# ScalarE multiplies the attention probabilities by the inverse row sums; the expert weights get two more slots

## Chip, cores and metric

One core of a Trainium2 chip runs the whole program. The metric is the device time of one execution in microseconds (us). A core has the matrix engine TensorE (PE in the profile), VectorE (DVE), ScalarE (ACT), GpSimd (POOL), and SyncE (SP), which here only issues transfers from HBM to SBUF. The engines run their own instruction lists in order and meet through semaphores.

## What is computed

Two transformer blocks over 256 tokens of width 1024, in f32. The first block is run as two layers. Each layer mixes tokens with three kinds of attention (four latent heads, four differential heads, eight window heads), then cross attention of four heads over a memory of 256 rows, then a feed-forward part. The second block has eight grouped-query heads beside a recurrence (rwkv) and a pooling branch, and ends in 16 experts of which each picks 32 tokens. All heads have a softmax; the differential ones subtract a second map:

```python
        s = s - slopes[None, None, :, None, None] * dist[:, None, None]
        p = jax.nn.softmax(s, axis=-1)
        a = p[:, 0] - lam * p[:, 1]
        return jnp.einsum('bhqs,bshd->bqhd', a.astype(v.dtype), v)
```

The experts read by far the most weights (192 units of 1 MB each, of some 355):

```python
    xg = jax.vmap(lambda hb, ib: hb[ib])(h, idx)
    hid = jax.nn.silu(jnp.einsum('becd,edf->becf', xg, w_gate)) * jnp.einsum('becd,edf->becf', xg, w_up)
    y = jnp.einsum('becf,efd->becd', hid, w_down) * vals[..., None].astype(h.dtype)
```

## The kernel before

**Attention.** Every engine walks the same list of steps `t` (`attention_steps`); at step `t`, head `t` is scored, head `t-2` is transposed, head `t-3` is multiplied with its values. In a layer the list HEAD_ITEMS has 20 entries: four latent heads ("mla"), eight entries for the four differential heads (maps m = 0 and m = 1 of each), eight window heads ("swa"). Cross attention (X_ITEMS) has 4 entries, the second block's GQA_ITEMS 8. Differential, window and grouped-query heads are scored in pairs, at even `t`.

At a step the engines do the following.

- TensorE (`attention_pe`): scores into one of two PSUM banks of `both_tiles` (L1034), for a pair into both; some unrelated weight products that fill the time (L199, L967, "memory"); the values of head `t-3` (L1162, L1178, L1188); the transposition of head `t-2` (L1129), which waits for the semaphore `probs_scaled`. Transposed probabilities and values share the two banks of `act_tiles`, so each must have been copied out before the second next is made.
- VectorE (`attention_dve`): `softmax_max_dve` copies the scores of head `t` out of PSUM (L1052 with distance, L1054 without; this frees the bank), finds the row maximum (L1056) and negates it (L1064, or L1060 and L1062 for window heads). Then `softmax_scale_dve` works on head `t-1`: inverse of the row sums (L1094), for the map m = 1 times lambda (L1097), two multiplications of 128x256 (L1100), and for m = 1 the subtraction of the two maps (L1109). Last comes side work, such as copying finished memory products (L990).
- ScalarE (`attention_act`): exponentials of head `t` in two halves with their row sums (L1077; a window head has a small one for its sink before, L1075), then side work, then the copy of the values of head `t-3` (L1250, L1252 or L1255) and of the transposed probabilities of head `t-2` (L1259).

Nothing reorders these lists. What ScalarE is given is done in this order, and each wait holds all that stands behind it.

The side work of ScalarE is a square root near the end of the heads of a layer (step 20), and much more in the second block (`second_act`): gates (L2774, L2796), keys (L2832, L2833, L2842), logarithm and decays (L2816 to L2824), with table loads between.

**Weights.** All weights come in one stream of 1 MB units, issued by SyncE in a fixed order. The layers use 8 slots in turn; the second block's dense part uses the ring of 5 (`dense_unit`), each issue waiting for `slots_free`. The 192 expert units use 21 slots: 13 at the top of the arena, the 5 of the ring, 3 in parameter and constant tiles. Of them 14 are filled early (EARLY_SLOTS), as the recurrence and the branches leave their memory (`recurrence_left`, `branches_left`), 5 as the ring comes free, 2 more without a wait; from then on the unit `s` waits for `expert_slots_used`. TensorE takes the slots in turn and waits at each for its load semaphore.

Of the kernel before, what the change touches and what calls it, by code (L numbers as in the profile page):

```python
# [21 lines left out]
NB = S // P  # L22
# [10 lines left out]
EARLY_SLOTS = 14  # L33
EXPERT_SLOTS = TOP_SLOTS + RING_SLOTS + 3
# [52 lines left out]
GATE_UNITS = 12  # L87
ROUTER_ROWS = (0, 0, 0, E_N)
# [87 lines left out]
class Weights:  # L176
# [6 lines left out]
    def start(self, base, slots, loaded, free):  # L183

        self.n, self.base = 0, base
# [31 lines left out]
class Program:  # L217
    def __init__(self, nc, ctx, io):
# [8 lines left out]
                   *(f"expert_slot_loaded_{s}" for s in range(EXPERT_SLOTS)),  # L227
# [4 lines left out]
        self.expert_slot_loaded = [self.sem(f"expert_slot_loaded_{s}") for s in range(EXPERT_SLOTS)]  # L232
# [20 lines left out]
        self.expert_slots = (top[7:10] + ends + [top[0], top[1], top[5], top[12], halves, top[11]] + [top[4], top[6], top[10]]  # L253
# [830 lines left out]

def softmax_scale_dve(p, dve, i, item):
# [4 lines left out]
    pr = p.pr[i % 4]  # L1090
# [1168 lines left out]
def second_pe(p, pe, w):  # L2259
    w.start(16 * DEPTH * LAYER_UNITS // SLOTS, p.ring_slots, p.slot_loaded, p.slots_free)  # L2260
# [245 lines left out]
    w.start(0, p.expert_slots, p.expert_slot_loaded, p.expert_slots_used)  # L2506
# [1168 lines left out]
```

## Time and profile before

| | us |
|---|---|
| median of 3 runs | 1803.08 (1802.34 to 1803.63) |
| the profiled execution | 1804.25 |
| its span | 1802.5 |
| TensorE busy | 1627.3 (90%) |
| VectorE busy | 784.2 (44%) |
| ScalarE busy | 373.5 (21%) |

The program falls into stretches: layer 0 up to about 465 us (its heads from 75 to 137, cross attention from 205 to 235), layer 1 in the same way some 462 us later, the second block's attention from 987 to 1062, its recurrence to 1267, the branches to 1344, router and selection to 1358, and the experts to the end. The page gives shares over the whole span. What an edit is worth is read in its own stretch: the busy time by stretch tells which engine has room, the timeline gives each instruction's start and length and how long its engine stood idle before it and for whom, and the chain of waits goes back from the last instruction. A matmul's length overlaps with the next one's, so TensorE's steps are read from start to start.

### The profile page before, as it was taken

The numbers are of one execution on the slowest core, as the hardware profiler recorded it, in microseconds if no ns is written. First come the engines' busy times: TensorE is split into PE (matmuls) and PEld (weight loads), VectorE is DVE, ScalarE is ACT, GpSimd is POOL, SyncE is SP. The second block draws the span as 40 slices with busy tenths as digits, with TensorE's granted clock in tenths as the row PEclk, the third lists the DMA queues.
The fourth block names the chain that finished last, engine by engine and source line by source line (L and its number), as shares of the span: only waits on it lengthen the run. The fifth ranks groups of instructions, "written<-read, shape, count | busy, mean of one in ns | idle before, by whom it ended". The sixth has DMA issues, their size and how long they took to land.

```text
span 1802.5 us, 26083 instructions
## 1 busy us (share of the span) xinstructions
PE 1627.3 (90%) x10862; PEld 1098.7 (61%) x10862; DVE 784.2 (44%) x1514; ACT 373.5 (21%) x953; POOL 2.2 (0%) x6
## 2 busy tenths in 40 slices
PE   8999999999999999999999999999999667667666
PEld 5867878884587787888558778888854101102011
DVE  3596567655539755765655583131421000000001
ACT  4253131110415412211021651111221000000001
POOL 0000000000000000000000000000000000000000
PEclk9999999999999999999999999999999866877766
DMA  9324335435542242543444231111788999999997
GB/s 388 118 71 145 136 118 203 182 146 188 219 145 75 105 167 77 197 187 146 187 164 147 87 116 51 49 59 63 303 323 325 421 421 421 421 421 420 421 420 321
DMA packets 55664, 386.35 MB, mean 214 GB/s; under 512 B 6272, under 2 KB 6784, under 8 KB 10752
## 3 DMA queue, kind: packets, MB, share of 16 engines
q1 hardware_dynamic: 53568, 375.15, 52.8%
q10 hardware_dynamic: 1984, 9.57, 1.4%
q8 instruction: 87, 1.43, 0.3%
q14 instruction: 25, 0.20, 0.0%
HBM read 383.65 MB, written 1.05 MB: 213 GB/s over the span
## 4 chain that ended last, share of the span: by engine, by line
PE 68%; DMA 22%; DVE 6%; ACT 2%; issue 1%; SPq 0%; PEldq 0%; DVEq 0%; PEld 0%; ACTq 0%
PE ps L199 49%; DMA arena<-in_stream 13%; DMA ring<-in_stream 6%; PE ps L2216 3%; DMA const<-in_stream 3%; PE ps L2197 3%; PE ps L1513 2%; PE ps L1034 2%; DVE small L1056 1%; PE ps L203 1%; DVE arena L1052 1%; PE ps L688 1%; PE ps L2357 1%; DVE arena L1100 1%; PE ps L1188 1%
## 5 line engine op out<-in xcount | busy, mean ns | idle before, releaser
L199 PE MATMUL ps<-arena 128*128 128x256 f32 (+4 forms) x2476 | 572.2, 498 | 77.3 <-DMA arena<-in_stream 71.9
L199 PEld LDWEIGHTS ps<-arena 128*128 128x128 f32 (+1 forms) x2476 | 324.2, 169 | 283.0 <-DMA arena<-in_stream 162.1
L199 PE MATMUL ps<-ring,arena 128*128 128x256 f32 (+5 forms) x1186 | 336.6, 526 | 39.3 <-DMA ring<-in_stream 34.4
L199 PE MATMUL ps<-arena,ring 128*128 128x256 f32 (+1 forms) x1228 | 284.2, 378 | 0.0
L199 PEld LDWEIGHTS ps<-ring,arena 128*128 128x128 f32 (+1 forms) x1186 | 177.6, 174 | 172.4 <-issue 76.4
L199 PEld LDWEIGHTS ps<-arena,ring 128*128 128x128 f32 x1228 | 221.1, 191 | 37.2 <-issue 9.9
L2527 PE MATMUL ps<-arena 128*32 128x512 f32 x230 | 153.7, 772 | 0.0
L2734 DVE TENSOR_TENSOR arena<-arena,ps 128x512 f32<-128x512 f32 x8 | 5.5, 687 | 250.5 <-PE ps L2527 250.5
L2749 DVE TENSOR_TENSOR x<-x,ps 128x512 f32<-128x512 f32 (+1 forms) x18 | 11.3, 628 | 139.3 <-PE ps L2629 139.3
L1077 ACT ACTIVATE arena<-arena,small 128x256 f32<-128x256 f32 x112 | 55.7, 498 | 76.0 <-DVE small L1064 76.0
L2527 PE MATMUL ps<-ring,arena 128*32 128x512 f32 x84 | 60.0, 816 | 0.0
L1660 ACT ACTIVATE arena<-arena 128x512 f32<-128x512 f32 x20 | 12.6, 630 | 179.4 <-DVE arena L1716 179.4
L1034 PE MATMUL ps<-arena 64*128 64x256 f32 (+3 forms) x256 | 46.8, 392 | 1.9 <-DVE arena L1052 1.3
L1690 DVE TENSOR_TENSOR arena<-ring,arena 128x1024 f32<-128x1024 f32 x38 | 45.4, 1221 | 2.1
L1056 DVE TENSOR_REDUCE small<-arena 128x2 f32<-128x512 f32 x56 | 38.4, 686 | 1.9
L1034 PEld LDWEIGHTS ps<-arena 64*128 64x128 f32 (+3 forms) x256 | 32.6, 187 | 10.0 <-issue 4.1
L1513 PE MATMUL ps<-arena 128*128 128x256 f32 x128 | 38.1, 379 | 0.0
L2216 PEld LDWEIGHTS ps<-arena 64*64 64x64 f32 x1152 | 34.4, 135 | 3.3 <-issue 3.3
L199 PE MATMUL ps<-par,arena 128*32 128x512 f32 x90 | 26.7, 823 | 10.0 <-DMA const<-in_stream 5.8
L2216 PE MATMUL ps<-arena 64*64 64x32 f32 x1152 | 35.5, 219 | 0.0
L1100 DVE TENSOR_SCALAR arena<-arena,small 128x256 f32<-128x256 f32 x112 | 34.5, 350 | 2.0
L1129 PE MATMUL ps<-const,arena 128*128 128x128 f32 x192 | 29.9, 279 | 4.6 <-ACT arena L1255 4.1
(431 smaller groups left out, 1887.1 us busy)
## 6 DMA issues: line engine op xcount, KB each, us to landing
arena<-in_stream SPq DMA_DIRECT2D x168, 1024.0 KB, 24.9
ring<-in_stream SPq DMA_DIRECT2D x160, 1024.0 KB, 6.4
par<-in_stream SPq DMA_DIRECT2D x9, 1024.0 KB, 26.7
const<-in_stream SPq DMA_DIRECT2D x9, 1024.0 KB, 27.0
par<-in_layer_par ACTq DMA_DIRECT2D x3, 1664.0 KB, 8.2
par<-in_stream SPq DMA_DIRECT2D x9, 512.0 KB, 24.2
const<-in_stream SPq DMA_DIRECT2D x9, 512.0 KB, 24.6
arena<-in_mem ACTq DMA_DIRECT2D x2, 1024.0 KB, 10.7
```

The source lines that it names most:

```text
L199: ins = self.pe.e.matmul(out, lhsT, rhs, start=start, stop=stop)
L203: return self._tell(self.pe.e.transpose(out, in_, identity))
L1034: ins = pe.e.matmul(bank[:, b * S:(b + 1) * S], a, k, start=j == 0, stop=j == len(parts) - 1)
L1056: dve.e.tensor_reduce(mx, sc, AX, ALU.max).then_inc(dve.step(), 1)
L1077: ins = act.e.activation(p.pr[i % 4][:, b, :], p.sc[i % 4][:, b, :], ACT.Exp, bias=nm[:, b:b + 1], scale=SCALE[kind], accum_out=sums[:, b: ...
L1100: ins = dve.e.tensor_scalar(pr[:, b, :], pr[:, b, :], sums[:, b:b + 1], None, ALU.mult)
L1129: ins = pe.e.transpose(bank[:, o:o + P], src[:, b, kb * P:(kb + 1) * P], p.c("ident"))
L1513: ins = (pe.e.matmul if end and last else w.mm)(out, left[:, k, :], right[:, k, :], start=k == 0, stop=end)
L1690: dve.e.tensor_tensor(t[n], a, b, ALU.subtract).then_inc(dve.event("weight_sums"), 1)
L2197: ins = pe.e.matmul(bank[r, o, :], a, b, start=j == 0, stop=j == len(ts) - 1)
L2216: ins = pe.e.matmul(bank[r, o, :].rearrange("p (g s) -> p g s", s=1 << n), left[r, o, :], rhs)
L2527: ins = (pe.e.matmul if e == GE - 1 else w.mm)(bank[r, :], src[:, k, r], slot_columns(u, e * 512, 512), start=k == 0, stop=k == KC - 1)
```

## The change

ScalarE gets a new function, `softmax_scale_act`. At step `t`, behind the exponentials of head `t`, it multiplies the two halves of head `t-1` by the inverse row sums. VectorE keeps the inverse (and lambda), and signals it as `row_shares`. For the map m = 1 the subtraction on VectorE waits for `second_scaled`, a signal that ScalarE gives.

The list of expert slots gets two more, `spare`, at its front: 23 slots, 16 of them early. The two first expert units go there, issued after the dense units 18 and 20. The SBUF memory is that of the scratch for dynamic DMA, which is set to 512 bytes. To stay within the number of semaphores, the spare slots and the ring slots use the load semaphores of the layers' slots on, with their own base counts (`bases`).

```diff
-EARLY_SLOTS = 14
-EXPERT_SLOTS = TOP_SLOTS + RING_SLOTS + 3
+EARLY_SLOTS = 16
+SPARE_SLOTS = 2
+EXPERT_SLOTS = SPARE_SLOTS + TOP_SLOTS + RING_SLOTS + 3
...
+SPARE_AFTER = (18, 20)
...
-        self.pe.e.wait_ge(self.loaded[s], self.base + 16 * len(slot_parts(self.slots[s])) * (r + 1))
+        self.pe.e.wait_ge(self.loaded[s], self.bases[s] + 16 * len(slot_parts(self.slots[s])) * (r + 1))
...
+def softmax_scale_act(p, act, i, item):
+
+    kind, h, m = item
+    act.e.wait_ge(p.sem("row_shares"), i + 1)
+    sums = p.sums[:, 4 * (i % 8):4 * (i % 8) + 4]
+    for b in range(NB):
+        ins = act.e.activation(p.pr[i % 4][:, b, :], p.pr[i % 4][:, b, :], ACT.Copy, scale=sums[:, b:b + 1])
+        if b < NB - 1:
+            ins.then_inc(act.step(), 1)
+        elif kind == "diff" and m == 1:
+            ins.then_inc(act.event("second_scaled"), 1)
+        else:
+            ins.then_inc(act.event("probs_scaled"), 1)
...
-    dve.e.reciprocal(sums[:, 0:2], sums[:, 0:2]).then_inc(dve.step(), 1)
-    dve.e.wait_ge(dve.steps, dve.n)
     if kind == "diff" and m == 1:
-        dve.e.tensor_scalar(sums[:, 0:2], sums[:, 0:2], p.lam[:, 0:1], None, ALU.mult).then_inc(dve.step(), 1)
+        dve.e.reciprocal(sums[:, 0:2], sums[:, 0:2]).then_inc(dve.step(), 1)
         dve.e.wait_ge(dve.steps, dve.n)
-    for b in range(NB):
-        ins = dve.e.tensor_scalar(pr[:, b, :], pr[:, b, :], sums[:, b:b + 1], None, ALU.mult)
-        if kind == "diff" and m == 1 or b < NB - 1:
-            ins.then_inc(dve.step(), 1)
-        else:
-            ins.then_inc(dve.event("probs_scaled"), 1)
+        dve.e.tensor_scalar(sums[:, 0:2], sums[:, 0:2], p.lam[:, 0:1], None, ALU.mult).then_inc(dve.event("row_shares"), 1)
+    else:
+        dve.e.reciprocal(sums[:, 0:2], sums[:, 0:2]).then_inc(dve.event("row_shares"), 1)
     if kind == "diff" and m == 1:
 
+        dve.e.wait_ge(p.sem("second_scaled"), h + 1)
         dve.e.wait_ge(p.sem("probs_scaled"), i)
-        dve.e.wait_ge(dve.steps, dve.n)
-        dve.e.tensor_tensor(p.pr[(i - 1) % 4], p.pr[(i - 1) % 4], pr, ALU.subtract).then_inc(dve.event("probs_scaled"), 1)
+        dve.e.tensor_tensor(p.pr[(i - 1) % 4], p.pr[(i - 1) % 4], p.pr[i % 4], ALU.subtract).then_inc(dve.event("probs_scaled"), 1)
...
             softmax_exp_act(p, act, n0 + scored, items[scored])
+        if 1 <= t <= len(items):
+            softmax_scale_act(p, act, n0 + t - 1, items[t - 1])
         beside(t)
...
             for v in range(BLOCK2_UNITS - RING_SLOTS):
                 dense_unit(v)
+                if v in SPARE_AFTER:
+                    expert_unit(SPARE_AFTER.index(v))
...
-    nc = bacc.Bacc("TRN2", target_bir_lowering=False, num_devices=1)
+    nc = bacc.Bacc("TRN2", target_bir_lowering=False, num_devices=1, dynamic_dma_scratch_size=512)
```

How the instructions stand, in the words of the compiled program; `small` holds maxima and row sums, `arena` scores, probabilities and their copies, `ps` is PSUM. ScalarE, differential heads of layer 0, before: exponentials of one map, a copy out of PSUM, exponentials of the next, a copy.

```order
L1077 ACTIVATE arena,small<-arena,small 128x256 [waits layer_0_probs_scaled,layer_0_max_found]
L1077 ACTIVATE arena,small<-arena,small 128x256
L1250 ACTIVATE arena<-ps 128x2x64 [waits act_tile_full]
L1077 ACTIVATE arena,small<-arena,small 128x256 [waits layer_0_probs_scaled,layer_0_max_found]
L1077 ACTIVATE arena,small<-arena,small 128x256
L1259 ACTIVATE arena<-ps 128x512 [waits act_tile_full]
L1075 ACTIVATE small<-small,par 128x2 [waits layer_0_probs_scaled,layer_0_max_found]
```

ScalarE, the same place, now:

```order
L1087 ACTIVATE arena,small<-arena,small 128x256 [waits layer_0_probs_scaled,layer_0_max_found]
L1087 ACTIVATE arena,small<-arena,small 128x256
L1101 ACTIVATE arena<-arena,small 128x256 [waits layer_0_row_shares]
L1101 ACTIVATE arena<-arena,small 128x256
L1271 ACTIVATE arena<-ps 128x2x64 [waits act_tile_full]
L1087 ACTIVATE arena,small<-arena,small 128x256 [waits layer_0_probs_scaled,layer_0_max_found]
L1087 ACTIVATE arena,small<-arena,small 128x256
L1101 ACTIVATE arena<-arena,small 128x256 [waits layer_0_row_shares]
L1101 ACTIVATE arena<-arena,small 128x256
L1280 ACTIVATE arena<-ps 128x512 [waits act_tile_full]
```

The two halves of the earlier map's multiplication (L1101) stand between the exponentials and the copy, and wait for `row_shares`.

VectorE, the end of a map m = 1 and the start of the next head, before:

```order
L1094 RECIPROCAL small<-small 128x2 [waits layer_0_probs_made]
L1097 TENSOR_SCALAR small<-small 128x2 [waits dve_steps]
L1100 TENSOR_SCALAR arena<-arena,small 128x256 [waits dve_steps]
L1100 TENSOR_SCALAR arena<-arena,small 128x256
L1109 TENSOR_TENSOR arena<-arena 128x512 [waits dve_steps,layer_0_probs_scaled]
L1052 SCALAR_TENSOR_TENSOR arena<-arena,ps 128x512 [waits layer_0_probs_made,both_tile_full]
L1056 TENSOR_REDUCE small<-arena 128x2 [waits both_tile_drained]
L1064 TENSOR_SCALAR small<-small 128x2 [waits dve_steps]
```

VectorE, the same place, now:

```order
L1119 RECIPROCAL small<-small 128x2 [waits layer_0_probs_made]
L1121 TENSOR_SCALAR small<-small 128x2 [waits dve_steps]
L1128 TENSOR_TENSOR arena<-arena 128x512 [waits layer_0_probs_scaled,layer_0_second_scaled]
L1062 SCALAR_TENSOR_TENSOR arena<-arena,ps 128x512 [waits layer_0_probs_made,both_tile_full]
L1066 TENSOR_REDUCE small<-arena 128x2 [waits both_tile_drained]
L1074 TENSOR_SCALAR small<-small 128x2 [waits dve_steps]
```

The two multiplications (L1100) are gone; the subtraction, now L1128, waits for `second_scaled`, and the next head's scores are copied behind it.

SyncE, from the last constants to the first expert units of the arena, before:

```order
L3419 DMA const<-in_const 128x2624
L3426 DMA ring<-in_stream 128x2048 [waits slots_free] x30
L3434 DMA arena<-in_stream 128x2048 [waits recurrence_left]
L3434 DMA arena<-in_stream 128x2048 x2
L3426 DMA ring<-in_stream 128x2048 [waits slots_free]
```

SyncE, the same place, now:

```order
L3440 DMA const<-in_const 128x2624
L3447 DMA ring<-in_stream 128x2048 [waits slots_free] x19
L3455 DMA spare<-in_stream 128x2048
L3447 DMA ring<-in_stream 128x2048 [waits slots_free] x2
L3455 DMA spare<-in_stream 128x2048
L3447 DMA ring<-in_stream 128x2048 [waits slots_free] x9
L3455 DMA arena<-in_stream 128x2048 [waits recurrence_left]
L3455 DMA arena<-in_stream 128x2048 x2
```

Two transfers to `spare` stand among the 30 dense units and wait for nothing of their own. The three into the arena still come behind `recurrence_left`; they hold the units 2 to 4 instead of 0 to 2.

## Rows read from the trace of the kernel before

**Rows 1.** The page, part 1: busy us, share of span, instructions.

```profile
PE 1627.3 (90%) x10862; PEld 1098.7 (61%) x10862; DVE 784.2 (44%) x1514; ACT 373.5 (21%) x953; POOL 2.2 (0%) x6
```

**Rows 2.** TensorE's waits, 60 to 1340 us: total, times, longest.

```profile
PE ps L1188 <- ACT arena L1259: 4.8, 4, 1.6
```

**Rows 3.** Busy time by stretch: heads stage, layer 0 (columns in rows 10).

```profile
76.00:136.00 60.00, 56.85 (x334) 42.74 (x333) 54.38 (x151) 33.80 (x114) 0.00 (x0) 1.00 0.21 71
```

**Rows 4.** Timeline, heads, layer 0: start, us, engine, line, op, [idle before].

```profile
84.49 1.13 PE L1034 MATMUL ps<-arena 32*128 32x256 f32 x8
...
98.72 0.51 ACT L1077 ACTIVATE arena<-arena,small 128x256 f32<-128x256 f32 x1 [0.66 <-DVE small L1064]
...
99.05 0.62 DVE L1100 TENSOR_SCALAR arena<-arena,small 128x256 f32<-128x256 f32 x2
...
99.72 0.26 ACT L1250 ACTIVATE arena<-ps 128x128 f32<-128x128 f32 x1
99.77 0.69 DVE L1109 TENSOR_TENSOR arena<-arena 128x512 f32<-128x512 f32 x1
100.38 0.68 DVE L1052 SCALAR_TENSOR_TENSOR arena<-arena,ps 128x512 f32<-128x512 f32 x1
...
102.02 0.51 ACT L1077 ACTIVATE arena<-arena,small 128x256 f32<-128x256 f32 x1 [2.04 <-DVE small L1064]
...
107.30 0.76 PEld L1034 LDWEIGHTS ps<-arena 64*128 64x128 f32 x8 [0.84 <-DVE arena L1052]
...
114.21 0.30 ACT L1075 ACTIVATE small<-small,par 128x2 f32<-128x2 f32 x1 [2.13 <-DVE small L1062]
...
126.47 1.13 PE L1034 MATMUL ps<-arena 64*128 64x256 f32 x8
```

**Rows 5.** L2832 by source: ns min/median/max, first and last start.

```profile
L2832 ACT ACTIVATE arena<-arena,par x4: 492/492/495, 1010.3 to 1012.7; 128x256 f32<-128x256 f32 x4
```

**Rows 6.** Timeline, latent heads: exponentials of head 1, first transposition.

```profile
79.75 0.51 ACT L1077 ACTIVATE arena<-arena,small 128x256 f32<-128x256 f32 x1 [1.07 <-DVE small L1064]
...
81.14 0.58 PEld L1129 LDWEIGHTS ps<-const,arena 128*128 128x128 f32 x4
```

**Rows 7.** Timeline, end of the heads stage, layer 0.

```profile
133.49 0.57 ACT L1259 ACTIVATE arena<-ps 128x512 f32<-128x512 f32 x1
...
134.09 1.28 ACT L1881 ACT_TABLE_LOAD   x1
...
135.59 0.36 ACT L1255 ACTIVATE arena<-ps 128x256 f32<-128x256 f32 x1
...
136.28 0.57 PEld L1129 LDWEIGHTS ps<-const,arena 128*128 128x128 f32 x4
```

**Rows 8.** Timeline, cross attention, layer 0, last head.

```profile
229.23 0.58 ACT L1259 ACTIVATE arena<-ps 128x512 f32<-128x512 f32 x1
...
229.87 1.99 PE L1188 MATMUL ps<-arena 128*128 128x256 f32 x8 [1.64 <-ACT arena L1259]
```

**Rows 9.** Timeline, second block's attention: TensorE after its waits.

```profile
1010.47 1.61 PE L2319 MATMUL ps<-arena,par 64*128 64x256 f32 x4 [1.51 <-ACT arena L1259]
...
1045.36 1.08 PE L1162 MATMUL ps<-arena 128*64 128x256 f32 x8 [1.50 <-ACT arena L1259]
...
1052.24 0.63 PE L1129 MATMUL ps<-const,arena 128*128 128x128 f32 x4 [1.76 <-ACT arena L1255]
```

**Rows 10.** Busy time by stretch, three stretches; one piece of the chain.

```profile
core 0: us, PE busy (x) PEld busy (x) DVE busy (x) ACT busy (x) POOL busy (x), PEclk, DMA share, GB/s
1055.00:1095.00 40.00, 39.26 (x502) 33.65 (x501) 26.92 (x42) 7.30 (x14) 0.00 (x0) 1.00 0.21 77
1340.00:1362.00 22.00, 18.13 (x113) 12.79 (x112) 10.12 (x31) 7.99 (x18) 0.00 (x0) 0.84 0.44 169
1362.00:1792.00 430.00, 301.06 (x1760) 66.17 (x1763) 26.48 (x54) 24.70 (x53) 0.00 (x0) 0.77 1.01 417
...
1740.29 51.52 DMA arena<-in_stream x2
```

More of the change, by code:

```diff
@@ L181, in __init__, with start @@
         self.owed = 0
-    def start(self, base, slots, loaded, free):
-        self.n, self.base = 0, base
+    def start(self, bases, slots, loaded, free):
+        self.n, self.bases = 0, bases
         self.slots, self.loaded, self.free = slots, loaded, free
@@ L226, in __init__ @@
                    *(f"slot_loaded_{s}" for s in range(SLOTS)),
-                   *(f"expert_slot_loaded_{s}" for s in range(EXPERT_SLOTS)),
+                   *(f"expert_slot_loaded_{s}" for s in range(EXPERT_SLOTS - SPARE_SLOTS - RING_SLOTS)),
                    *(f"{ring}_tile_{what}" for ring in ("act", "dve", "both", "gate") for what in ("full", "drained")))
@@ L231, in __init__ @@
         ring = self.sb("ring", RING_SLOTS * UNIT)
-        self.expert_slot_loaded = [self.sem(f"expert_slot_loaded_{s}") for s in range(EXPERT_SLOTS)]
+        own = [self.sem(f"expert_slot_loaded_{s}") for s in range(EXPERT_SLOTS - SPARE_SLOTS - RING_SLOTS)]
+        rest = EARLY_SLOTS - SPARE_SLOTS
+        self.expert_slot_loaded = (self.slot_loaded[RING_SLOTS:RING_SLOTS + SPARE_SLOTS] + own[:rest]
+                                   + self.slot_loaded[:RING_SLOTS] + own[rest:])
+        layers, second = DEPTH * 16 * LAYER_UNITS // SLOTS, 16 * BLOCK2_UNITS // RING_SLOTS
+        self.expert_slot_base = ([layers] * SPARE_SLOTS + [0] * rest + [layers + second] * RING_SLOTS
+                                 + [0] * (len(own) - rest))
         self.expert_slots_used = self.sem("expert_slots_used")
@@ L251, in __init__ @@
         ends = [self.par[:, par_w - UNIT:par_w], self.const[:, CONST_W - UNIT:CONST_W]]
-        self.expert_slots = (top[7:10] + ends + [top[0], top[1], top[5], top[12], halves, top[11]] + [top[4], top[6], top[10]]
+        spare = self.sb("spare", SPARE_SLOTS * UNIT)
+        spares = [spare[:, j * UNIT:(j + 1) * UNIT] for j in range(SPARE_SLOTS)]
+        self.expert_slots = (spares + top[7:10] + ends + [top[0], top[1], top[5], top[12], halves, top[11]] + [top[4], top[6], top[10]]
                              + self.ring_slots + top[2:4])
@@ L1089, in softmax_scale_dve @@
     sums = p.sums[:, 4 * (i % 8):4 * (i % 8) + 4]
-    pr = p.pr[i % 4]
     if kind == "swa":
@@ L2259, in second_pe @@
 def second_pe(p, pe, w):
-    w.start(16 * DEPTH * LAYER_UNITS // SLOTS, p.ring_slots, p.slot_loaded, p.slots_free)
+    w.start([16 * DEPTH * LAYER_UNITS // SLOTS] * RING_SLOTS, p.ring_slots, p.slot_loaded, p.slots_free)
     ready = token_rows(p, DEPTH)
@@ L2505, in second_pe @@
     w.flush()
-    w.start(0, p.expert_slots, p.expert_slot_loaded, p.expert_slots_used)
+    w.start(p.expert_slot_base, p.expert_slots, p.expert_slot_loaded, p.expert_slots_used)
     pe.e.wait_ge(p.sem("expert_rows"), 1)
@@ L3356, in _ @@
                 p.stage = f"layer_{l}"
-                w.start(l * (16 * LAYER_UNITS // SLOTS), p.slots, p.slot_loaded, p.slots_free)
+                w.start([l * (16 * LAYER_UNITS // SLOTS)] * SLOTS, p.slots, p.slot_loaded, p.slots_free)
                 layer_pe(p, pe, w, l)
@@ L3438, in _ @@
                 dense_unit(v)
+                if v in SPARE_AFTER:
+                    expert_unit(SPARE_AFTER.index(v))
             e.wait_ge(p.sem("recurrence_left"), 1)
-            for s in range(3):
+            for s in range(SPARE_SLOTS, SPARE_SLOTS + 3):
                 expert_unit(s)
             dense_unit(BLOCK2_UNITS - RING_SLOTS)
-            at = 3
+            at = SPARE_SLOTS + 3
             for n, slots in enumerate(BRANCHES_LEFT):
```

## The prediction

> **What bounds the kernel now.** The page's first part comes first: TensorE is busy 90% of the span [rows 1]. That is an average over two regimes, so the next view is the busy time by stretch. From 1362 us to 1792 us the DMA share is 1.01 at 417 GB/s, and the chain of waits there is one weight transfer behind the other [rows 10]: transfers set the expert stage. Ahead of it TensorE sets the time, and whatever it waits for is added to the end. The list of TensorE's waits from 60 us to 1340 us holds no DMA; the largest waits are for ScalarE's copies, led by 4.8 us at L1188 [rows 2]. So the question for the first half of the change is one of order: which of ScalarE and VectorE is late when TensorE asks?
>
> In the heads stage of a layer (76 us to 136 us) TensorE is busy 56.85 us of 60, VectorE 54.38 and ScalarE 33.80 [rows 3]. Read alone, this asks for work to be moved from VectorE to ScalarE. But TensorE lacks only 3.15 us there, which is the most that relief can return per layer, and ScalarE stands in the middle of a dependency loop: its free time is waiting for VectorE's maxima, and cannot be filled with work that must be done before the next copy.
>
> **The price of a division on ScalarE.** The nearest row is L2832: ACTIVATE, 128x256 f32, SBUF to SBUF, one scale per partition, 492 ns. It alternates with L2833 of the same shape, four times each, and its four starts lie between 1010.3 and 1012.7: 0.80 us for each two instructions [rows 5]. So a head's two divisions hold ScalarE 0.80 us and are complete 0.89 us after they start (0.40 + 0.49). Bounds: 0.6 us from below, since ScalarE's copy of twice the width takes 0.57 [rows 7] and each half costs at least half of it, and 0.98 from above, without overlap. I take 0.80, the row with the same shape and operands. On VectorE the two take 0.62 us [rows 4]; 56 heads have them (20 + 4 in each of two layers, 8 in the second block).
>
> The Trainium skill, page "ScalarE: Activation LUTs", section "Rules for kernel authors", speaks against the move: multiplications belong on VectorE. If simply every head paid the difference of the engines, 56 x (0.80 - 0.62) = 10.1 us would be added; by the loops below it is 14.1 us, since the order counts, not the sum.
>
> **Heads stage, differential heads (four pairs).** The second map of a pair needs its division before VectorE's subtraction L1109. Before, VectorE does all of this by itself. Now ScalarE runs the next head's exponentials first, then the division, and VectorE stands still until then, with the next head's maximum, the next bank's release and so TensorE's next scores queued behind it. Once filled, this closes a loop over two heads, with durations of [rows 4]: exponentials of the odd head 1.00 (98.72 to 99.72), division of the even head 0.80, copy of the transposed probabilities 0.49 (0.57 less overlap [rows 7]), exponentials of the next even head 1.00, division of the odd head 0.89, hand-over 0.04, subtraction until the next instruction 0.61 (99.77 to 100.38), maximum until the exponentials 1.64 (100.38 to 102.02). The sum is 6.47 us. Before, four pairs took 107.30 - 84.49 = 22.81 us, 5.70 each. After: a first pair of 5.8 while the loop fills, three of 6.47, and 0.6 for a memory copy of VectorE that falls into it once: 25.8 us. **+3.0 us per layer.** If the copy of the transposed probabilities slips beside the loop, it closes over TensorE's scores at about 6.13 us, and the term is +1.7.
>
> **Latent heads (four).** The first transposition started at 81.14. The exponentials of head 1 start at 79.75; 1.00 + 0.89 + 0.07 later is 81.71 [rows 6]. **+0.56 us.**
>
> **Window heads (eight).** Four score groups from 107.30 to 126.47, 6.4 us apart [rows 4]. ScalarE's work for two heads becomes 2 x (0.20 + 1.00 + 0.80 + 0.49) + 0.3 = 5.3 us (0.20 is the sink's exponential, 0.30 less overlap [rows 4]), under TensorE's own pace of about 5.9. VectorE is relieved, ScalarE is just not the bound, but it enters this stretch late. I take **+0.3 us**, from -1.0 to +1.0.
>
> **The end of the stage.** After the last exponentials, one more division stands ahead of the copy at 133.49 and one ahead of the table load at 134.09. The copy L1255 that frees the bank for the last transposition (136.28) started 1.50 after 134.09. New: 133.49 + 0.80 + 0.49 + 0.80 + 1.50 + 0.36 + 0.07 = 137.51. **+1.2 us** [rows 7].
>
> One layer: 0.56 + 3.0 + 0.3 + 1.2 = 5.1 us, from 2.6 (loop at 6.13, window heads -1.0, end +0.8) to 6.5. Two layers: **+10.1 us**.
>
> **Cross attention.** ScalarE runs the last head's exponentials, then a copy of values, then at 229.23 the copy of probabilities, for which TensorE waits 1.64 us at L1188 [rows 8]. The division of the head before is put ahead of both copies: +0.80, once in each of two layers, **+1.6 us**. VectorE's smaller load is worth nothing here, since nobody waits for it.
>
> **Second block.** ScalarE carries gates and decays beside these heads. At 1010.47 TensorE already waits 1.51 us for ScalarE's copy; at 1045.36 it waits 1.50 us; at 1052.24 it waits 1.76 us [rows 9]. One division comes ahead of the first, another ahead of the second, a third ahead of the last, and from each point on TensorE works without a gap: 3 x 0.80 = **+2.4 us**. The other five find ScalarE waiting for TensorE. If TensorE's own delay covers part, +0.8 remains.
>
> **The two expert slots.** SyncE's queue now issues two units after dense units 18 and 20; nothing in it waits in front of them. They fall near 1062 us to 1095 us, where the DMA share is 0.21 [rows 10], and the ring of five weights ahead covers one 2.5 us transfer: no cost. At 1340 us to 1362 us the share is 0.44: all slots are full and transfers rest until the experts free one. With 23 slots, two of the units moved after 1362 us are already there. 430 us x 417 GB/s is 179.3 MB, 171 units of 1.0486 MB, 2.51 us each: **-5.0 us**, the end of the last transfer (1791.81) and all behind it move by this. What shifts the start of the experts shifts the rest, so both halves add up. The smaller DMA scratch has no row; no queue of the page is one of GpSimd's. I take nothing for it; the near bound is that the two units gain nothing.
>
> **Sum.** 10.1 + 1.6 + 2.4 - 5.0 = +9.1 us. The profiled execution took 1804.25 us with a span of 1802.5; the median of the three runs is 1803.08, 1.2 below it. The sum is made on the profile, 1813.4, and read against the median: **1812.2 us**. Its own range: low 2 x 2.6 + 1.6 + 0.8 - 5.0 = +2.6 (1805.7), high 2 x 6.5 + 1.6 + 2.4 - 3 = +14 (1817).
>
> **Rivals.** (A) Relief, faster: VectorE is the bound of the heads and the division hides as the change's name says. For it: VectorE's 54.38 of 60 us, and the chain through L1052 and L1100. It decides if the two-head loop closes under the present 5.70 us, which needs the subtraction not to wait for the exponentials. Then TensorE's 3.15 us per layer come back, nothing is lost elsewhere: -6.3 - 5.0, 1791.8 us. The Trainium skill, page "Perfetto Trace Analysis", section "Optimizing Scalar/DVE Operations", points this way: with DVE saturated, offloading to Scalar may make sense. Against it: the loop above. Chance 0.12. (B) A draw: the window heads return 2 us per layer, the loop closes at 6.13, one term of the second block shows: 2 x 0.9 + 1.6 + 0.8 - 5.0 = -0.8, about 1802.3. Chance 0.14. (C) The slots bring nothing, because the last transfer is ruled by slot releases in the expert stage and not by the amount: +14.1, 1817.2 us. Against it is the share of 1.01 throughout. Chance 0.08. My forecast has 0.66.
>
> **Numbers.** About 0.2% (3.6 us) is what a measurement of this kernel can tell from no change: 1799.5 to 1806.7. Slower: most of the forecast and C, 0.72. Within: B and the forecast's low edge, 0.15. Faster: A and a little of B, 0.13. The range 1801.5 to 1817.5 holds the forecast, B and C, and leaves out A.
>
> **What would show it.** In the profile after: two divisions of 0.49 us, 0.40 apart, behind each pair of exponentials on ScalarE; the subtraction on VectorE idle 1.9 to 2.2 us before it, for ScalarE; score groups of the differential heads 6.1 to 6.5 us apart; the waits at L1188 and at the three places of the second block 0.8 us longer or that much later; the DMA's last landing behind the experts' start by 5 us less. It would be wrong if VectorE does not wait at the subtraction, or if score groups stay under 5.8 us.

## The result and the profile after

The changed kernel takes **1815.18 us** (median of four runs, 1812.87 to 1816.19), where the kernel before takes 1803.11 (1802.34 to 1803.63). The ratio is 1.0065, with a 95% interval of 1.0049 to 1.0081: slower by 12.1 us, or 0.65% by the ratio. The execution that was profiled took 1812.87 us with a span of 1811.1, so between the two profiles the distance is 8.6 us. The table places it. A stretch of heads runs from a layer's first scores to its first cross scores. "Second block" is the start of its first scores, counted from zero; "rest" is all that follows.

| us, in the profiles | before | after | difference |
|---|---|---|---|
| heads, layer 0 | 129.95 | 134.70 | +4.75 |
| cross attention 0 to heads 1 | 332.05 | 334.20 | +2.15 |
| heads, layer 1 | 129.87 | 134.72 | +4.85 |
| cross attention 1 to second block | 320.52 | 321.30 | +0.78 |
| start of the second block | 987.26 | 999.93 | +12.67 |
| rest | 815.24 | 811.17 | -4.07 |
| span | 1802.5 | 1811.1 | +8.6 |

The page's first part, to be read against [rows 1]:

```profile
PE 1623.4 (90%) x10862; PEld 1098.2 (61%) x10862; DVE 751.8 (42%) x1402; ACT 416.1 (23%) x1065; POOL 2.1 (0%) x6
```

VectorE lost 112 instructions and 32.4 us of work, ScalarE gained 112 and 42.6 us. The move was made, and it didn't pay. Busy time by stretch, of the heads of layer 0 (against [rows 3]) and of the expert stage (against [rows 10]):

```profile
76.00:136.00 60.00, 55.28 (x314) 40.37 (x313) 41.12 (x107) 43.38 (x140) 0.00 (x0) 1.00 0.20 71
...
1376.00:1801.00 425.00, 294.20 (x1759) 66.44 (x1756) 26.40 (x54) 24.68 (x53) 0.00 (x0) 0.78 1.01 417
```

In the same 60 us VectorE is relieved from 54.38 to 41.12 us, and yet TensorE does less: 55.28 against 56.85. The expert stage streams as before, with a share of 1.01 at 417 GB/s.

TensorE's waits, 60 to 1350 us (who waited for whom: total, times, longest), against [rows 2]:

```profile
PE ps L1207 <- ACT arena L1280: 6.3, 4, 2.4
PE ps L1197 <- ACT arena L1280: 5.8, 8, 1.1
PE ps L1181 <- ACT arena L1280: 5.7, 4, 2.3
PE ps L201 <- ACT arena L414: 3.7, 4, 0.9
PE ps L1148 <- ACT arena L1276: 3.4, 5, 2.6
PE ps L2340 <- ACT arena L1280: 2.3, 1, 2.3
```

Lines have moved: L1207 was L1188, and L1280 (ScalarE's copy of transposed probabilities) was L1259. Five of the six are waits for one of the attention's copies by ScalarE, which now stand behind a division; before, the three largest were 4.8, 4.1 and 3.9 us. The new division is L1101. Timeline of one turn of the loop in the differential heads (start, us, engine, line, operation, [idle before]):

```profile
97.91 0.51 ACT L1087 ACTIVATE arena<-arena,small 128x256 f32<-128x256 f32 x1 [2.02 <-DVE small L1074]
...
98.90 0.89 ACT L1101 ACTIVATE arena<-arena,small 128x256 f32<-128x256 f32 x2
...
99.70 0.57 ACT L1280 ACTIVATE arena<-ps 128x512 f32<-128x512 f32 x1
...
100.18 0.50 ACT L1087 ACTIVATE arena<-arena,small 128x256 f32<-128x256 f32 x1
...
101.16 0.90 ACT L1101 ACTIVATE arena<-arena,small 128x256 f32<-128x256 f32 x2
...
102.09 0.69 DVE L1128 TENSOR_TENSOR arena<-arena 128x512 f32<-128x512 f32 x1 [1.92 <-ACT arena L1101]
102.69 0.68 DVE L1062 SCALAR_TENSOR_TENSOR arena<-arena,ps 128x512 f32<-128x512 f32 x1
...
104.33 0.51 ACT L1087 ACTIVATE arena<-arena,small 128x256 f32<-128x256 f32 x1 [2.12 <-DVE small L1074]
```

Both idle times belong to one loop. ScalarE's is hardly new (2.04 us before, [rows 4]); VectorE's is: before, it had no such wait at the subtraction. VectorE stands still for 1.92 us until the second map is divided, and ScalarE then stands still for 2.12 us until VectorE, late, has the next maximum. The turn takes 104.33 - 97.91 = 6.42 us; between score groups, the four pairs take 25.51 us where they took 22.84.

Cross attention, TensorE's last wait in layer 0 and in layer 1, and what the engine did right after it in layer 0 (busy time by stretch, columns as in [rows 10]):

```profile
235.55 2.99 PE L1207 MATMUL ps<-arena 128*128 128x256 f32 x8 [2.43 <-ACT arena L1280]
...
704.47 1.99 PE L1207 MATMUL ps<-arena 128*128 128x256 f32 x8 [2.43 <-ACT arena L1280]
```

```profile
235.00:237.00 2.00, 1.45 (x5) 1.26 (x6) 1.87 (x3) 1.29 (x4) 0.00 (x0) 0.85 0.03 8
237.00:239.00 2.00, 2.00 (x8) 1.56 (x6) 0.57 (x1) 0.42 (x1) 0.00 (x0) 0.50 0.00 0
239.00:241.00 2.00, 1.31 (x6) 0.84 (x5) 0.94 (x2) 0.78 (x2) 0.00 (x0) 0.80 0.00 0
```

The wait grew from 1.64 [rows 8] to 2.43 us in both layers, by the 0.79 of a division. In layer 0 the granted clock then fell to 0.50, the 1.2 GHz level (0.50 over 237 to 239 us), and the same eight matmuls took 2.99 us instead of 1.99; in layer 1 it stayed at 1.00. The three places of the second block, against [rows 9]:

```profile
1023.94 1.19 PE L2340 MATMUL ps<-arena,par 64*128 64x256 f32 x4 [2.31 <-ACT arena L1280]
...
1059.61 1.08 PE L1181 MATMUL ps<-arena 128*64 128x256 f32 x8 [2.30 <-ACT arena L1280]
...
1067.30 0.63 PE L1148 MATMUL ps<-const,arena 128*128 128x128 f32 x4 [2.56 <-ACT arena L1276]
```

Each wait is longer by 0.80 us (1.51, 1.50 and 1.76 before).

### The profile page after: what moved, and what is told of

It is laid out like the page before. It is cut to its first block, busy times and chain, and to the rows that moved or that the text cites. A ratio compares the mean times of both kernels' runs of the same rounds, so it can differ in the third digit from the quotient of the medians.

```text
span 1811.1 us, 26082 instructions
## 1 busy us (share of the span) xinstructions
PE 1623.4 (90%) x10862; PEld 1098.2 (61%) x10862; DVE 751.8 (42%) x1402; ACT 416.1 (23%) x1065; POOL 2.1 (0%) x6
## 4 chain that ended last, share of the span: by engine, by line
PE 68%; DMA 21%; ACT 6%; DVE 3%; issue 1%; SPq 0%; DVEq 0%; ACTq 0%
PE ps L201 49%; DMA arena<-in_stream 11%; DMA ring<-in_stream 10%; PE ps L2237 3%; PE ps L2218 3%; PE ps L1534 2%; PE ps L1044 2%; ACT arena L1087 2%; ACT arena L1101 1%; PE ps L205 1%; PE ps L698 1%; PE ps L2378 1%; DVE small L1066 1%; PE ps L1207 1%; PE ps L1148 1%
## 5 line engine op out<-in xcount | busy, mean ns | idle before, releaser
L201 PE MATMUL ps<-arena 128*128 128x256 f32 (+4 forms) x2396 | 555.5, 489 | 75.0 <-DMA arena<-in_stream 69.7
L201 PE MATMUL ps<-ring,arena 128*128 128x256 f32 (+4 forms) x1132 | 326.8, 518 | 29.9 <-DMA ring<-in_stream 25.4
L2548 PE MATMUL ps<-arena 128*32 128x512 f32 x208 | 140.0, 778 | 0.0
L1087 ACT ACTIVATE arena<-arena,small 128x256 f32<-128x256 f32 x112 | 55.7, 499 | 64.2 <-DVE small L1074 64.2
L2548 PE MATMUL ps<-ring,arena 128*32 128x512 f32 x80 | 53.2, 772 | 0.0
L1101 ACT ACTIVATE arena<-arena,small 128x256 f32<-128x256 f32 x112 | 50.1, 495 | 0.1
L201 PE MATMUL ps<-spare,arena 128*32 128x512 f32 (+1 forms) x124 | 23.6, 679 | 12.5 <-DMA spare<-in_stream 12.5
```

What stands on the lines that cost most here:

```text
L201: ins = self.pe.e.matmul(out, lhsT, rhs, start=start, stop=stop)
L1087: ins = act.e.activation(p.pr[i % 4][:, b, :], p.sc[i % 4][:, b, :], ACT.Exp, bias=nm[:, b:b + 1], scale=SCALE[kind], accum_out=sums[:, b: ...
L1101: ins = act.e.activation(p.pr[i % 4][:, b, :], p.pr[i % 4][:, b, :], ACT.Copy, scale=sums[:, b:b + 1])
L2548: ins = (pe.e.matmul if e == GE - 1 else w.mm)(bank[r, :], src[:, k, r], slot_columns(u, e * 512, 512), start=k == 0, stop=k == KC - 1)
```

## The experiments

The theory: the heads and the slots are two separate effects, about +14 and -5 us. The first comes from ScalarE's in-order list, in which the division of the second map closes a loop with VectorE's subtraction. The rivals: a flat price of every division on ScalarE, wherever it stands; VectorE's relief as a gain that something else hides; slots that bring nothing.

Most kernels differ from the changed one in one rule. Where `on_act` is false, VectorE multiplies, as it did before:

```diff
+def on_act(i, item):
+    kind, h, m = item
+    return RULE
...
 def softmax_scale_act(p, act, i, item):
+    if not on_act(i, item):
+        return
```

To keep the signals of both dividing engines in order, an engine whose predecessor in the list was the other one waits for `probs_scaled` first; the counts that are waited for follow the rule. Results, all against the kernel before on the same chip:

| kernel | median us (range, runs) | ratio to before, 95% interval | heads 0 / 1 | second block | rest |
|---|---|---|---|---|---|
| e1_slots_only | 1799.21 (1797.49 to 1801.13, 11) | 0.998, 0.9971 to 0.9989 | 129.96 / 129.85 | 987.62 | 809.98 |
| e5_one_slot | 1800.89 (1799.49 to 1802.38, 10) | 0.9984, 0.9975 to 0.9994 | 129.97 / 129.88 | 987.76 | 811.64 |
| e2_divide_only | 1820.92 (1818.0 to 1822.5, 4) | 1.0104, 1.0088 to 1.0119 | 134.71 / 134.71 | 999.66 | 816.44 |
| e3_second_map_dve | 1808.04 (1804.85 to 1810.47, 10) | 1.0027, 1.0018 to 1.0037 | 131.34 / 131.34 | 995.45 | 812.75 |
| e6_only_second_map | 1806.18 (1803.76 to 1807.71, 10) | 1.0018, 1.0008 to 1.0027 | 133.64 / 133.65 | 995.41 | 810.09 |
| e4_ahead | 1812.17 (1811.63 to 1814.53, 4) | 1.0056, 1.0041 to 1.0072 | 131.92 / 131.92 | 997.33 | 812.47 |
| e9_not_cross | 1811.88 (1811.12 to 1812.4, 5) | 1.0046, 1.0032 to 1.006 | 134.75 / 134.72 | 996.86 | 813.64 |
| e8_later_stages | 1806.11 (1803.09 to 1808.23, 10) | 1.0016, 1.0006 to 1.0025 | 129.98 / 129.87 | 991.10 | 812.30 |
| e7_window_even | 1797.3 (1796.04 to 1797.88, 6) | 0.9966, 0.9954 to 0.9978 | 129.36 / 129.27 | 986.99 | 807.11 |

### Each half alone

```diff
 # e1_slots_only
+    return False
 # e5_one_slot: the same, and
-EARLY_SLOTS = 16
-SPARE_SLOTS = 2
+EARLY_SLOTS = 15
+SPARE_SLOTS = 1
-SPARE_AFTER = (18, 20)
+SPARE_AFTER = (18,)
 # e2_divide_only: all divisions on ScalarE, and
-EARLY_SLOTS = 16
-SPARE_SLOTS = 2
+EARLY_SLOTS = 14
+SPARE_SLOTS = 0
-SPARE_AFTER = (18, 20)
+SPARE_AFTER = ()
```

e2_divide_only also drops the buffer `spare` and goes back to the larger DMA scratch.

e1_slots_only: 

> The kernel after with all divisions back on VectorE; only the two expert slots and the small DMA scratch remain. Slot theory: two transfers of 2.51 us are gone from the saturated stretch, so about 5.0 us under the kernel before, 1798.1; the heads stage of layer 0 (first scores to first scores of cross attention, 129.95 us in the trace before) unchanged within 0.2. Rival (the two slots bring nothing, the end is ruled by slot releases): 1803.1. Rival (the measured 12.1 us over before against 8.6 between the two profiles comes from the slots): over 1798.1, with the gain of single runs spread.

e5_one_slot: 

> All divisions on VectorE, one spare slot instead of two. Slot theory: half of two slots' gain; the stretch from the second block's first scores to the end 815.24 before, 809.98 with two slots, so about 812.6 with one. Rival (the gain comes from the small DMA scratch or the order of slots, not from the number of units already there): 810.0.

e2_divide_only: 

> The kernel before with all divisions on ScalarE and no more slots or scratch change. If the halves add up, the time is that of after plus the slots' 5.0: about 1820, 17 us over before by the medians, or 14 us by the terms of the prediction. Heads stage of layer 0 about 134.7 us as after. Rival (the halves overlap, since a later start of the experts costs less than its length): under 1817.

With the slots alone the heads stay where they were, and the whole gain lies in the rest: 809.98 against 815.24 is -5.3 us. Between the changed kernel and e2_divide_only the slots are again worth 5.3 (816.44 against 811.17). By the medians they are worth 3.6 (1799.21 against 1802.83, where I had expected 5.0) and 5.7. The timeline of SyncE's queue in e1_slots_only shows both slots filled long before the experts begin, at the places that the prediction named, and refilled as soon as the experts have used them:

```profile
1062.56 0.43 SPq L3498 DMA_DIRECT2D spare<-in_stream  x1
...
1095.83 0.43 SPq L3498 DMA_DIRECT2D spare<-in_stream  x1
...
1361.05 1.98 SPq L3498 DMA_DIRECT2D spare<-in_stream  x2
```

The second block starts where it did (987.62 against 987.26), and what follows is shorter. The rival in which the slots bring nothing falls. But not all of the 5.3 us are transfers. The experts' first matmuls, before and in e1_slots_only, and the last weight transfer of the chain in e1_slots_only:

```profile
1357.96 1.13 PE L2559 MATMUL ps<-arena 128*128 128x128 f32 x8 [0.79 <-issue]
```

```profile
1358.74 1.13 PE L2623 MATMUL ps<-arena 128*128 128x128 f32 x8 [0.79 <-issue]
...
1761.13 27.24 DMA arena<-in_stream
```

From the experts' start to the last landing it was 1791.81 - 1357.96 = 433.85 us before ([rows 10]) and 433.96 in e2_divide_only; with one slot it is 432.11, with two 429.63, and 429.21 in the changed kernel. So the first slot takes 1.7 us off the transfers and the second 2.5 (a unit takes 2.51), and the two together 4.2 to 4.8. What lies behind the last landing took 10.7 us before and 9.2 in e1_slots_only, with the granted clock at 0.50 from 1792 to 1796 us before and at 1.00 from 1788 to 1792 us here; why the clock differs there stays open.

e5_one_slot, with -3.6 in the rest, fits neither the 812.6 of half the gain nor the rival's 810.0: of its 3.6 us 1.7 are transfers, 1.2 lie ahead of the experts and 0.7 behind the last landing. Since the transfers shrink with the number of slots, the rival in which only the small scratch or the order of the slots brings the gain falls; a kernel with the small scratch and no slot was not run, so the scratch by itself is not shown to cost or bring nothing.

The divisions alone cost 1816.1 - 1802.5 = 13.6 us between the profiles and 18.1 between the medians. The halves add up to -3.6 + 18.1 = +14.5 between medians, where the change has +12.1, and to -4.9 + 13.6 = +8.7 between profiles, where it has +8.6.

### Which division costs

```diff
 # e3_second_map_dve
+    return not (kind == "diff" and m == 1)
 # e6_only_second_map
+    return kind == "diff" and m == 1
```

e3_second_map_dve: 

> The kernel after, but the second map of each differential head (8 of 56 entries) is divided on VectorE again, ahead of its subtraction. Loop theory: VectorE no longer stands still behind the next exponentials, the two-head loop of 6.4 us is gone, score groups of differential heads are 5.2 to 5.7 us apart, the heads stage falls by about 4 us per layer, 1815.2 - 8 = about 1807. Price theory (every entry on ScalarE costs the difference of the engines, 0.18 us): 8 entries bring 1.4 us, 1813.8.

e6_only_second_map: 

> ScalarE divides only the second map of each differential pair (four per layer); VectorE divides all else; both extra slots stay. Counterpart of e7_window_even, where ScalarE divided only first maps there. Theory one, the stretch that the second map's division adds is closed through VectorE: exponentials of the next even head 1.00, division 0.89, hand-over 0.04, subtraction 0.61, maximum until the odd head's exponentials 1.64, and then the step from odd to even head, 2.04, as VectorE alone set it before: 6.22 us per pair, against 5.70: three or four pairs, about +1.6 to +2 us per layer, heads at 131.5 to 132, and 1799.2 + 3.5 = 1802.7. Theory two, only both divisions together fill the loop: taking the first map's 0.80 out of the sum of 6.47 leaves 5.67, no more than before: heads at 130, and about 1799.2, as with the slots alone. If the second map carried the whole price, heads would stand at 134 or more, 1807.

Four divisions of twenty in a layer go back to VectorE in e3_second_map_dve, and 3.4 of the 4.8 us of the heads go with them (I had expected about 4). e6_only_second_map is the mirror: those four alone on ScalarE give +3.7 us (133.64 against 129.96). Its four pairs take 25.48 us, as in the changed kernel (25.51; before 22.84). So four divisions of a layer's twenty carry most of the term, and a flat price per division falls. My own arithmetic fell too: I expected +1.6 to +2 per layer here, and 1802.7 us, where the median is 1806.18. A turn in e6_only_second_map, where L1123 is ScalarE's division, L1151 VectorE's and L1171 the subtraction:

```profile
98.05 0.51 ACT L1087 ACTIVATE arena<-arena,small 128x256 f32<-128x256 f32 x1 [2.02 <-DVE small L1074]
98.12 0.62 DVE L1151 TENSOR_SCALAR arena<-arena,small 128x256 f32<-128x256 f32 x2
...
100.29 0.51 ACT L1087 ACTIVATE arena<-arena,small 128x256 f32<-128x256 f32 x1 [0.67 <-DVE small L1074]
...
101.29 0.89 ACT L1123 ACTIVATE arena<-arena,small 128x256 f32<-128x256 f32 x2
...
102.21 0.69 DVE L1171 TENSOR_TENSOR arena<-arena 128x512 f32<-128x512 f32 x1 [1.63 <-ACT arena L1123]
...
104.46 0.51 ACT L1087 ACTIVATE arena<-arena,small 128x256 f32<-128x256 f32 x1 [2.12 <-DVE small L1074]
```

The turn is 6.41 us. From 100.29 to 104.46 it is the old sum: exponentials, division, hand-over, subtraction, maximum, 4.17 us. The other part, 98.05 to 100.29, is 2.24 us where I had put 2.04. That was the wrong number: the 2.04 of [rows 4] is how long ScalarE stood idle before 102.02, and the step itself was 104.25 - 102.02 = 2.23 us already in the kernel before:

```profile
104.25 0.51 ACT L1077 ACTIVATE arena<-arena,small 128x256 f32<-128x256 f32 x1 [0.66 <-DVE small L1064]
```

With 2.23 in its place the expected sum is 6.41, as measured; the theory behind it holds, and the one by which only both divisions together fill the loop (heads at 130) falls. In the changed kernel this part is 100.18 - 97.91 = 2.27, filled by ScalarE (exponentials, division, copy); here it is filled by VectorE (division, then the next maximum), with 0.67 us of room on ScalarE. Two paths of the same length lie side by side, so taking the first map's division off ScalarE gives nothing back.

Where the heads of layer 0 spend their time, from the first scores of one kind to those of the next (layer 1 agrees within 0.1 us):

| us, layer 0 | latent | differential | window | end of the stage |
|---|---|---|---|---|
| before | 9.62 | 22.84 | 19.14 | 78.35 |
| changed kernel | 10.03 | 25.51 | 19.75 | 79.41 |
| e3_second_map_dve | 10.03 | 23.14 | 18.75 | 79.42 |
| e6_only_second_map | 9.62 | 25.48 | 20.18 | 78.36 |
| e7_window_even | 9.61 | 23.14 | 18.33 | 78.28 |

The fourth second map is divided when the first window heads are already scored, so its price falls into the next column: in e6_only_second_map that first window group takes 6.85 us instead of 5.81, which is the 1.04 that the pairs lack of +3.7. Without this late entry the window heads are shorter than before by 0.4 us in e3_second_map_dve. So there VectorE's relief is a gain, which the late entry hides in the changed kernel.

In e3_second_map_dve the second map stays with VectorE (L1151), and the subtraction (L1159) follows without a wait:

```profile
100.28 0.61 DVE L1151 TENSOR_SCALAR arena<-arena,small 128x256 f32<-128x256 f32 x2
...
101.00 0.69 DVE L1159 TENSOR_TENSOR arena<-arena 128x512 f32<-128x512 f32 x1
101.61 0.68 DVE L1062 SCALAR_TENSOR_TENSOR arena<-arena,ps 128x512 f32<-128x512 f32 x1
```

### The order alone

```diff
 # e4_ahead, in attention_act at step t
+        ahead = 1 <= t <= len(items) and items[t - 1][0] == "diff" and items[t - 1][2] == 1
+        if ahead:
+            softmax_scale_act(p, act, n0 + t - 1, items[t - 1])
         if scored is not None:
             softmax_exp_act(p, act, n0 + scored, items[scored])
-        if 1 <= t <= len(items):
+        if 1 <= t <= len(items) and not ahead:
             softmax_scale_act(p, act, n0 + t - 1, items[t - 1])
```

e4_ahead: 

> The kernel after, every division still on ScalarE, but that of a second map stands ahead of the next head's exponentials instead of behind them. Loop theory: the loop loses 1.00 us of exponentials and the copy: maximum 1.52, inverse and lambda 0.45, division 0.93, subtraction 0.61, next maximum 1.6, TensorE's scores about 0.5, so 5.6 us per two heads against 6.4; about 2.5 us per layer, 1815.2 - 5 = about 1810. Price theory (order does not matter, same instructions on the same engines): 1815.

Here ScalarE does all the work that it does in the changed kernel; only the second map's division stands before the next exponentials instead of behind them:

```profile
99.29 0.91 ACT L1101 ACTIVATE arena<-arena,small 128x256 f32<-128x256 f32 x2
100.10 0.49 ACT L1087 ACTIVATE arena<-arena,small 128x256 f32<-128x256 f32 x1
100.22 0.69 DVE L1128 TENSOR_TENSOR arena<-arena 128x512 f32<-128x512 f32 x1 [0.97 <-ACT arena L1101]
...
102.22 1.13 PE L1044 MATMUL ps<-arena 32*128 32x256 f32 x8
...
102.47 0.51 ACT L1087 ACTIVATE arena<-arena,small 128x256 f32<-128x256 f32 x1 [1.13 <-DVE small L1074]
```

VectorE's wait falls from 1.92 to 0.97 us, the third and fourth pair take 6.06 and 6.11 us instead of 6.43 and 7.03 (I had expected 5.6 for a pair), and the heads take 131.92 us, 2.8 less per layer with not one instruction less. So 2.8 of the 4.8 us of a layer come from the place in the list, not from the work. Of 5.6 us gained in two layers the median keeps 3.0, and the profiled span 1.3: there cross attention 1 to second block took 324.22 us, against 321.30, with the granted clock at 0.89 between 690 and 720 us, and the rest 812.47 against 811.17.

### Cross attention and the second block

```diff
 # e9_not_cross
+    return kind != "x"
 # e8_later_stages
+    return kind in ("x", "gqa")
```

e9_not_cross: 

> The kernel after, but the eight cross-attention entries are divided on VectorE. Term theory: the 0.80 us per layer at the first of TensorE's last value products goes, and with it the clock's fall there (granted clock 0.83 from 230 to 240 us after, 1.00 before): from first cross scores to the next layer's first scores 332.05 us as before against 334.20 after, and 320.5 against 321.3 in the second layer; 1815.2 - 1.6 - 1.4 = 1812.2, less where single runs lost the clock in both layers. Rival (the spread of 3.3 us of after's runs has another source than this place): the median falls by 1.6 only and the runs still spread by 3 us.

e8_later_stages: 

> ScalarE divides only in cross attention and in the second block, the heads of the layers are VectorE's again; two slots kept. Term theory: heads stage 129.95 us as before, cross +0.8 per layer and a fall of the clock now and then, second block +2.4, so 1799.2 + 1.6 + 2.4 = 1803.2, up to 2 us more for the clock. Rival (moving work from VectorE costs nothing where ScalarE is 20% busy): 1799.

With the cross attention's four divisions back on VectorE, both stretches behind the heads are what they were: 332.05 and 320.53 us. So all of +2.15 and +0.78 is due to them. The clock goes with the wait. Busy time by stretch, 220 to 250 and 1000 to 1075 us, first of the changed kernel, then of e9_not_cross:

```profile
220.00:250.00 30.00, 26.31 (x105) 19.02 (x103) 12.65 (x20) 10.84 (x28) 0.00 (x0) 0.94 0.20 71
...
1000.00:1075.00 75.00, 67.22 (x319) 52.91 (x320) 45.45 (x82) 57.43 (x115) 0.00 (x0) 0.98 0.28 99
```

```profile
220.00:250.00 30.00, 26.94 (x115) 20.00 (x114) 16.96 (x31) 7.72 (x21) 0.00 (x0) 1.00 0.21 70
...
1000.00:1075.00 75.00, 68.85 (x313) 53.41 (x312) 43.21 (x77) 55.32 (x112) 0.00 (x0) 0.93 0.27 97
```

The first loss is gone with its wait, but the second block, which has the same instructions in both kernels, has a lower clock in this execution, and the rest takes 813.64 us against 811.17: of 3.07 us won ahead of the second block 2.5 are lost behind it. The median fell by 3.3 us, to 1811.88 where I had expected 1812.2, and the runs spread over 1.3 us instead of 3.3. So the rival (1.6 us less only, and still 3 us of spread) is out. e8_later_stages is the complement: heads as before, then +0.80, +2.2 and, in the rest, 812.30 against 809.98, +2.3. Here it was layer 1 whose cross attention fell to a lower clock (0.94 from 690 to 720 us) and layer 0 whose did not. The median lies 6.9 above that of e1_slots_only (6.5 by the ratios, as the chips differ), where I had expected 4.0, and up to 2 more for the clock. The profiled spans lie 5.8 apart; what the other runs lost beyond that is not shown. The rival, that these stages cost nothing, falls.

### First maps and three window heads alone

```diff
 # e7_window_even
+    return (kind == "diff" and m == 0 or kind == "swa" and i % 2 == 0) and i < 18
```

e7_window_even: 

> ScalarE divides only the first maps of differential heads and every second window head but the last two: where VectorE ends the chain and ScalarE has room. Loop theory: VectorE's steps in the second half of the heads stage shrink, about 1 us less per layer, heads stage 128.9 against 129.95 us; with the slots 1797.2. Rival (TensorE itself sets that stretch): as with the slots alone, 1799.2, heads stage 129.95. Relief rival in full: 3.15 us per layer, 1793.

ScalarE divides the first maps and three of the eight window heads of a layer, and both slots stay. Busy time, heads of layer 0:

```profile
76.00:136.00 60.00, 57.38 (x337) 43.34 (x336) 50.58 (x137) 39.60 (x129) 0.00 (x0) 1.00 0.20 71
```

TensorE has 57.38 us, more than before (56.85), and the heads take 129.36 us, 0.6 less than with the slots alone, where I had expected 1.0; the expected 1797.2 us came true all the same. By the table above the window heads give 0.8 us (18.33 against 19.14), while the first maps cost 0.3 (23.14 against 22.84), as they do in e3_second_map_dve. They cost so little although VectorE's subtraction needs the first map too: its division is done a head earlier, and the subtraction does not wait for it (as in the lines of e3_second_map_dve above). A version that leaves the first maps with VectorE was not run.

At 1797.3 us this is the fastest version, 0.34% faster than the kernel before and 17.9 us faster than the changed one. Against e1_slots_only the intervals of the ratios overlap, so that distance (1.9 between medians) rests on the heads' 1.2 us in the two profiles. Behind the heads the profile is another 2.9 us shorter than that of e1_slots_only, of which 1.7 lie between two score groups of the second block (17.62 against 19.27 us), with the granted clock at 1.00 from 1005 to 1025 us here and at 0.91 there. The instructions there are the same in both kernels, so I take this for chance; one trace of each does not show it.

## Why the prediction was right, and where its steps missed

The forecast, 1812.2 us and slower, came true in sign and mechanism, 3.0 us under the median. On the profile it said +9.1 us and measured is +8.6, but part of that closeness is luck: the heads came to 0.5 us less than forecast and cross attention to 1.3 more, the slots took 0.4 less off the transfers, and two gains of 0.9 us each, at the router and behind the last landing, were in no term. By its steps:

- **The price of a division.** Two starts 0.80 apart and 0.89 to the end were taken from L2832; L1101 shows 0.89 in the loop. It held.
- **Differential heads.** The loop was put at 6.47 us and closes at 6.42; VectorE's wait, given as 1.9 to 2.2, is 1.92. The term was +3.0 and is +2.67, because the loop fills over two pairs and not one: groups lie 5.89, 6.16, 6.43 and 7.03 apart, the last with the memory copy in it. e4_ahead and e3_second_map_dve show the cause, by order and by place. What the prediction's sum did not see is the equally long path through VectorE, which e6_only_second_map showed.
- **Latent heads, window heads, end of the stage.** +0.56 was +0.4 (10.03 against 9.62 us from the first scores to the first differential ones). +0.3 was +0.6 (110.55 to 130.30, against 19.14 us), with the fourth second map's division in it: late entry, as the prediction named it, less some relief. +1.2 was +1.1. A layer came to +4.75 and +4.85 against the forecast 5.1. The range given for a layer, 2.6 to 6.5, does not follow from its parts: with the loop at 6.13, the window heads at -1.0 and the end at +0.8 they add up to 2.1, and with the window heads at +1.0 to 5.8. The forecast's own range so is 1804.6 to 1815.6, and the measured median lies close to its upper end.
- **Cross attention.** +0.80 per layer was right for layer 1. In layer 0 the term was mis-sized, +2.15: the longer wait was followed by a fall of the clock to its 1.2 GHz level, which cost 1.35 us more. The step counted the wait and not what TensorE's clock does after it.
- **Second block.** Three times +0.80 was right to 0.01 us. By the last of the three, TensorE stands 1067.30 - 1052.24 = 15.1 us later. At the start of the experts it is 14.2: 0.9 us came back by then, at the router, where the same 36 matmuls took 6.84 us before (granted clock 0.50 from 1350 to 1354 us) and 5.76 after (0.78 from 1364 to 1368 us). This was not foreseen.
- **The slots.** -5.0, the time of two units, was -4.2 in e1_slots_only and -4.6 in the changed kernel, from the experts' start to the last landing. The -5.3 of the whole rest in e1_slots_only comes near -5.0 only because what lies behind the last landing ran 1.5 us shorter, at a higher granted clock.
- **From the profile to the median.** The sum came to 1813.4 on the profile, and the profiled execution took 1812.87. I then took 1.2 off, since the profile of before lay that much above its median. The profile of after lies 2.3 below its own. The granted clocks of after's four executions are 0.943, 0.941, 0.940 and 0.939, in the order of their times from 1812.87 to 1816.19; falls of the clock that differ in number would do this. e9_not_cross points to cross attention: without its divisions the median falls by 3.3 us, twice what the two waits of 0.80 are worth, and the spread shrinks. But only one of the four executions has a trace, so where the others lost their time stays open.
- **The rivals.** Relief of VectorE (A) fell: VectorE was relieved and the loop closed above 5.70. The Trainium skill, page "Perfetto Trace Analysis", section "Optimizing Scalar/DVE Operations", says that offloading to Scalar may make sense with DVE saturated. At 54.38 of 60 us it was close to that. The trace disagrees for the second maps, whose result DVE itself needs at once; it agrees for the window heads of e7_window_even, whose result only TensorE needs and which took 0.8 us less. The draw (B) needed window heads that give back 2 us; they cost 0.6. The slots did not bring nothing (C).

## What to carry to other kernels

Before work is moved from a busy engine to an idler one, follow who needs its result, and how soon. If the giving engine needs it for its very next step, as the second maps here, the move adds two hand-overs and the receiving engine's queue to its path, and the busy shares say nothing of that. Move results that only a third engine needs (the window heads) or that are needed a step later (the first maps, at 0.3 us a layer), and put them ahead of the receiver's next long work if they are urgent. Look for a second path of nearly the same length before you count on what taking a part back will return. And measure the two halves of a change apart: here the slots alone were 0.2% faster and the move alone 1.0% slower.

## What the hardware showed unexpectedly

At the last head of cross attention TensorE waits for ScalarE's copy once in each layer. In the kernels whose cross attention is divided on VectorE (the one before, e1, e5, e6, e7 and e9) this wait is 1.64 us, and the granted clock stayed at 1.00 behind it in all twelve places. Where ScalarE divides (the changed kernel, e2, e3, e4 and e8) it is 2.43 us, and in six of ten places the clock fell to 0.50 behind it: in layer 0 of all but e8, and in layer 1 of e4 and e8. In the other four, with the same instructions around it, it did not. The changed kernel has one of each, layer 0 (235 to 241 us) and layer 1 (704 to 708 us).

Where the clock fell, 1.35 to 2.9 us were lost beyond the longer wait: the stretch behind the heads is longer than before by 2.15 us in layer 0 of the changed kernel, by 2.2 in layer 1 of e8_later_stages, and by 3.7 in layer 0 of e3_second_map_dve and layer 1 of e4_ahead, and 0.80 of each is the wait. So a change that lengthens TensorE's waits can cost more than their sum, and the excess varies with the execution. The kernels with ten runs spread accordingly: over 5.6 and 5.1 us with the long wait (e3, e8), over 2.9 and 4.0 with the short one (e5, e6).
